# First half unit of weights on GpSimd's DMA queue, and the first k-tile's norm weights from one row

**Profile.** How to read it: one execution, slowest core, us unless ns; L and a number is a source line. 1 busy time by engine, 2 the same in 40 slices (tenths; PEclk the granted TensorE clock), 3 DMA queues, 4 the chain that set the end, 5 groups by cost and what they waited for, 6 DMA issues and landing times.

```text
span 482.3 us, 6678 instructions; the slowest of 8 cores (481.0 to 482.3 us)
## 1 busy us (share of the span) xinstructions
PE 472.9 (98%) x2488; PEld 400.2 (83%) x2488; DVE 337.6 (70%) x556; ACT 301.5 (63%) x485; POOL 56.2 (12%) x39
## 2 busy tenths in 40 slices
PE   7999999999999999999999999999999999999995
PEld 7787899888898888888898888888888787788884
DVE  2579899838645665679344464678786897787895
ACT  3787878734363445563436685876667957758773
POOL 0000000053920000087800000000000000000000
PEclk9999999999999999999999999999999999999999
DMA  6972255000410005000247665736847779556591
GB/s 172 249 248 86 87 172 174 4 1 0 118 58 1 0 1 165 11 0 1 88 122 256 191 179 172 220 129 190 237 152 251 235 201 308 174 161 186 164 288 71
DMA packets 21362, 66.64 MB, mean 138 GB/s; under 512 B 4051, under 2 KB 4435, under 8 KB 20947
## 3 DMA queue, kind: packets, MB, share of 16 engines
q1 hardware_dynamic: 21331, 66.23, 45.1%
HBM read 65.69 MB, written 0.52 MB: 137 GB/s over the span
## 4 chain that ended last, share of the span: by engine, by line
PE 96%; DMA 2%; DVE 1%; ACT 1%; SPq 0%; issue 0%; DVEq 0%; ACTq 0%
PE Z L453 18%; PE Z L455 17%; PE Z L454 17%; PE S L431 5%; PE Z L474 3%; PE Z L476 3%; PE Z L475 3%; PE S L617 3%; PE S L629 2%; DMA x_raw<-in_x 2%; PE Z L584 2%; PE Z L583 2%; PE Z L582 2%; PE S L773 1%; PE S L789 1%; PE S L539 1%
## 5 line engine op out<-in xcount | busy, mean ns | idle before, releaser
L1383 DVE TENSOR_TENSOR w_lo<-w_raw,w_hi 128x1024 fp32r<-128x1024 f32 x107 | 128.0, 1230 | 38.7 <-ACT w_hi L911 38.4
L911 ACT ACTIVATE w_hi<-w_raw 128x1024 fp32r<-128x1024 f32 x107 | 108.9, 1056 | 26.1 <-DMA w_raw<-in_a_in 10.6
L453 PE MATMUL Z<-w_hi,XS 128*128 128x512 f32 x192 | 78.0, 406 | 0.0
L455 PE MATMUL Z<-w_hi,XS 128*128 128x512 f32 x192 | 75.0, 391 | 0.0
L454 PE MATMUL Z<-w_lo,XS 128*128 128x512 f32 x192 | 74.9, 390 | 0.0
L2006 POOL TENSOR_TENSOR E<-E,T 128x512 f32<-128x512 f32 x14 | 23.9, 1707 | 180.6 <-ACT E L1030 180.1
L455 PEld LDWEIGHTS Z<-w_hi,XS 128*128 128x128 f32 x192 | 36.0, 188 | 7.7
L453 PEld LDWEIGHTS Z<-w_hi,XS 128*128 128x128 f32 x192 | 36.2, 188 | 6.4
L454 PEld LDWEIGHTS Z<-w_lo,XS 128*128 128x128 f32 x192 | 36.2, 189 | 6.3
L453 PE MATMUL Z<-w_hi,MHI 128*128 128x512 f32 x64 | 27.8, 434 | 0.0
L1512 DVE TENSOR_TENSOR E<-CW 128x512 f32<-128x512 f32 x28 | 26.8, 998 | 0.0
(11 more groups left out here) (306 smaller groups left out, 1068.6 us busy)
## 6 DMA issues: line engine op xcount, KB each, us to landing
w_raw<-in_a_in SPq DMA_DIRECT2D x39, 512.0 KB, 4.1
w_raw<-in_b_in SPq DMA_DIRECT2D x24, 512.0 KB, 4.5
w_raw<-in_mem_kv SPq DMA_DIRECT2D x16, 512.0 KB, 4.6
w_raw<-in_a_out SPq DMA_DIRECT2D x12, 512.0 KB, 4.4
w_raw<-in_b_out SPq DMA_DIRECT2D x12, 512.0 KB, 5.7
x_raw<-in_x SPq DMA_DIRECT2D x7, 512.0 KB, 14.7
w_raw<-in_kv SPq DMA_DIRECT2D x4, 512.0 KB, 4.5
MT<-in_memt SPq DMA_DIRECT2D x1, 1024.0 KB, 6.1
```

The costliest lines, as they stand in the source:

```text
L453: mm(bank(j), hi(k), wh, start=(n == 0), stop=False)
L455: ins = mm(bank(j), lo(k), wh, start=False, stop=end)
L911: A(w_hi[slot(u)][:, :, :], w_raw[slot(u)][:, :, :], ACT.Copy).then_inc(s_w_hi, 1)
L1383: TT(w_lo[slot(u)][:, :, :], w_raw[slot(u)][:, :, :], w_hi[slot(u)][:, :, :].bitcast(F32), ALU.subtract)\
```

**Old kernel.**

| what | value |
|---|---|
| time, median of 2 executions | 494.38 us (483.95 and 504.81) |
| the profiled execution | 484.12 us |
| its span, slowest core (core 0) | 482.3 us |
| granted TensorE clock of the cores | 0.996 to 1.000 of full |
| TensorE (PE) busy | 472.9 us, 98% |
| VectorE, ScalarE, GpSimd busy | 337.6, 301.5, 56.2 us |
| PE's share of the chain of waits that ended last | 96%; DMA 2% |
| DMA issues on other queues than SyncE's | none |

**Computes.**

```python
xn = rms_norm(h, pre_norm_g[layer])                 # h * rsqrt(mean(h*h) + eps) * g
z  = jnp.einsum('bsd,de->bse', xn, a_w_in[layer])   # layer 0: q, f, i, g, mem q, mem g
...                                                 # HGRN2 mixer + memory attention, output product
h  = h + rms_norm(y, post_norm_g[layer])            # then a second layer, with sliding-window attention
```

**Patch.** SyncE no longer issues the first half unit of weights: GpSimd does, as its first instruction, on its own queue. The second half of x's k-tile 0 becomes SyncE's second transfer and `pre_col` its third. For k-tile 0 a new column `pre_first` is used: ScalarE's queue loads the norm's weights as one row of 2048 on one partition, TensorE multiplies every 16th of it with a one (the row of 128 as stationary operand turns into a column), and VectorE copies the column from PSUM. The warm-up products go from 14 + 2 + 4 to 4 + 2 + 1.

```diff
-WARM = 14
-WARM_PRE = 2
-WARM_X = 4
+WARM = 4
+WARM_TURN = 2
+WARM_X = 1
...
+        pre_first = keep("pre_first", [P, 1])
+        pre_row = at("pre_row", A1 + 4, [P, 2 * KB * P])
...                                              # TensorE
             warm(WARM)
-            pe.wait_ge(s_pre, 16)
-            warm(WARM_PRE)
+            pe.wait_ge(s_pre_row, 16)
+            mm(S[:, 3, 0:2], strided(pre_row[0:1, :], 0, (2 * KB, P)), ones[0:1, 0:2], start=True, stop=True).then_inc(s_pre_turn, 1)
+            warm(WARM_TURN)
             pe.wait_ge(s_xhi_half, 1)
             warm(WARM_X)
...                                              # SyncE
             sp.dma_start(x_raw[:, 0, 0:HALF], t["x0"][0, 0, :, 0, :]).then_inc(s_x_first, 16)
+            sp.dma_start(x_raw[:, 0, HALF:], t["x0"][1, 0, :, 0, :]).then_inc(s_x_in[0], 16)
             sp.dma_start(pre_col[:, :, :], t["pre"]).then_inc(s_pre, 16)
-            sp.dma_start(w_raw[0][:, 0, :], t[src][i][:, 0, :]).then_inc(s_w_first, 16)
-            sp.dma_start(x_raw[:, 0, HALF:], t["x0"][1, 0, :, 0, :]).then_inc(s_x_in[0], 16)
             load_x(1)
...                                              # ScalarE; x_high(0) takes pre_first too
+            act.dma_start(pre_row[0:1, :], t["pre"].rearrange("p l k -> (p l k)").unsqueeze(0)).then_inc(s_pre_row, 16)
             nc.scalar.preload_act_table_set("natural_log_exp_and_others")
-            act.wait_ge(s_pre, 16)
+            act.wait_ge(s_pre_first, 1)
             act.wait_ge(s_x_first, 16)
-            A(XS[:, 0, 0, 0, :], x_raw[:, 0, 0:HALF], ACT.Copy, scale=pre_col[:, 0, 0:1]).then_inc(s_xhi_half, 1)
+            A(XS[:, 0, 0, 0, :], x_raw[:, 0, 0:HALF], ACT.Copy, scale=pre_first[:, :]).then_inc(s_xhi_half, 1)
             act.wait_ge(s_w_first, 16)
             A(w_hi[0][:, 0], w_raw[0][:, 0], ACT.Copy).then_inc(s_w_hi_half, 1)
             x_high(0, HALF)
+            act.wait_ge(s_pre, 16)
             x_high(1)
...                                              # VectorE; x_low(0) takes pre_first too
-            dve.wait_ge(s_pre, 16)
+            dve.wait_ge(s_pre_turn, 1)
+            COPY(pre_first[:, :], S[:, 3, 0:1]).then_inc(s_pre_first, 1)
+            dve.wait_ge(s_pre_first, 1)
...                                              # GpSimd, first of all
+            first, at_ = UNITS[0]
+            nc.gpsimd.dma_start(w_raw[0][:, 0, :], t[first][at_][:, 0, :]).then_inc(s_w_first, 16)
             nc.gpsimd.memset(level_f[1][:, :, :], 0.0).then_inc(s_zero, 1)
```

More of the change, by code:

```diff
@@ L270, in build @@
         s_pre, s_first, s_const = sem("s_pre"), sem("s_first"), sem("s_const")
+        s_pre_row, s_pre_turn, s_pre_first = sem("s_pre_row"), sem("s_pre_turn"), sem("s_pre_first")
         s_x_in = [sem(f"s_x_in{k}") for k in range(KB)]
@@ L926, in x_high @@
                 act.wait_ge(s_x_in[k], 16)
+                scale = pre_first[:, :] if first else pre_col[:, 0, k:k + 1]
                 if not first:
-                    A(xhi[0][:, k, :], x_raw[:, k, 0:HALF], ACT.Copy, scale=pre_col[:, 0, k:k + 1])
-                A(xhi[1][:, k, 0:OWN], x_raw[:, k, HALF:HALF + OWN], ACT.Copy, scale=pre_col[:, 0, k:k + 1])
-                A(xhi[1][:, k, OWN:][:, ::-1], x_raw[:, k, HALF + OWN:], ACT.Copy, scale=pre_col[:, 0, k:k + 1]).then_inc(s_xhi, 1)
+                    A(xhi[0][:, k, :], x_raw[:, k, 0:HALF], ACT.Copy, scale=scale)
+                A(xhi[1][:, k, 0:OWN], x_raw[:, k, HALF:HALF + OWN], ACT.Copy, scale=scale)
+                A(xhi[1][:, k, OWN:][:, ::-1], x_raw[:, k, HALF + OWN:], ACT.Copy, scale=scale).then_inc(s_xhi, 1)
             def x_square(p):
                 A(SQ[:, p], x_raw[:, 2 * p:2 * p + 2, :], ACT.Square).then_inc(s_xsq, 1)
+            act.dma_start(pre_row[0:1, :], t["pre"].rearrange("p l k -> (p l k)").unsqueeze(0)).then_inc(s_pre_row, 16)
             nc.scalar.preload_act_table_set("natural_log_exp_and_others")
-            act.wait_ge(s_pre, 16)
+            act.wait_ge(s_pre_first, 1)
             act.wait_ge(s_x_first, 16)
-            A(XS[:, 0, 0, 0, :], x_raw[:, 0, 0:HALF], ACT.Copy, scale=pre_col[:, 0, 0:1]).then_inc(s_xhi_half, 1)
+            A(XS[:, 0, 0, 0, :], x_raw[:, 0, 0:HALF], ACT.Copy, scale=pre_first[:, :]).then_inc(s_xhi_half, 1)
             act.wait_ge(s_w_first, 16)
@@ L1387, in _ @@
             nc.vector.memset(eps_c[:, :], EPS).then_inc(s_set, 1)
-            dve.wait_ge(s_pre, 16)
+            dve.wait_ge(s_pre_turn, 1)
+            COPY(pre_first[:, :], S[:, 3, 0:1]).then_inc(s_pre_first, 1)
+            dve.wait_ge(s_pre_first, 1)
             def x_low(k, first=0):
                 dve.wait_ge(s_xhi, k + 1)
+                scale = pre_first[:, :] if first else pre_col[:, 0, k:k + 1]
                 for half, a, b in ((0, 0, HALF), (1, 0, OWN))[1 if first else 0:]:
-                    STT(xlo[half][:, k, a:b], x_raw[:, k, half * HALF + a:half * HALF + b], pre_col[:, 0, k:k + 1],
+                    STT(xlo[half][:, k, a:b], x_raw[:, k, half * HALF + a:half * HALF + b], scale,
                         xhi[half][:, k, a:b].bitcast(F32), ALU.mult, ALU.subtract)
-                STT(xlo[1][:, k, OWN:][:, ::-1], x_raw[:, k, HALF + OWN:], pre_col[:, 0, k:k + 1],
+                STT(xlo[1][:, k, OWN:][:, ::-1], x_raw[:, k, HALF + OWN:], scale,
                     xhi[1][:, k, OWN:].bitcast(F32)[:, ::-1], ALU.mult, ALU.subtract).then_inc(s_xlo, 1)
@@ L1405, in _ @@
             dve.wait_ge(s_xhi_half, 1)
-            STT(XS[:, 0, 1, 0, :], x_raw[:, 0, 0:HALF], pre_col[:, 0, 0:1], XS[:, 0, 0, 0, :].bitcast(F32), ALU.mult, ALU.subtract)\
+            STT(XS[:, 0, 1, 0, :], x_raw[:, 0, 0:HALF], pre_first[:, :], XS[:, 0, 0, 0, :].bitcast(F32), ALU.mult, ALU.subtract)\
                 .then_inc(s_xlo_half, 1)
@@ L1410, in _ @@
             x_low(0, HALF)
+            dve.wait_ge(s_pre, 16)
             x_low(1)
```

**Outcome.** Change in run time: +0.61%.

| | before | changed kernel |
|---|---|---|
| median of the executions compared | 484.07 us | 486.96 us |
| ratio | 1 | 1.0061, 95% interval 1.0048 to 1.0074 |
| profiled execution | 484.12 us | 487.18 us |
| its span, slowest core | 482.3 us (core 0) | 485.4 us (core 1) |
| mean of its eight cores' spans | 481.73 us | 484.26 us |

The change makes the kernel slower by 0.6%, about 2.9 us.

The account below looks back on a forecast made before the run. The prediction took TensorE to bound the kernel (98% of the span) and summed 484.12 - 0.9 = 483.2 us, put at 483.3 for spread of executions. The range was 481 to 494, with 0.90 for within 2%.

Parts of the forecast that it names:

- TensorE bounds the kernel, with almost no waits once it has its first operands; the change acts on the first 10 us: Whole kernel: TensorE busy 98% of the span; at the start, the first product at 9.17 should come about 2.2 us earlier.
- the 0.52 at the sums: Sums of squares, kernel before: TensorE had waited 0.52 us for VectorE's last addition when they started at 43.16.
- The weights, issued about a microsecond earlier, should land near 6 us: Kernel start: first half unit of weights, on GpSimd's queue beside the activations instead of third in line, lands near 6 us.
- The row with 31 GB/s: Profile before, 3 to 4 us: the weights' queue was read as mostly idle, 31 GB/s against 358 later.
- The column from the row comes by 4 us and blocks nothing: Kernel start: the column made from a row is there by 4 us and holds nothing up.
- An earlier TensorE only waits longer at the sums of squares, and the end moves by what x moves, 0.9 us: Sums of squares: the earlier start is lost waiting; x's transfers, each issued 0.47 us sooner, gain 0.5 to 1.3 us.
- the strongest counter-case: Kernel start: 7 warm-ups leave TensorE idle at 1.2 GHz, first 24 products take twice their 5.4 us; 488 us, no separate chance.

**Why the prediction was wrong.**

The main cause in the changed kernel's traces is TensorE's clock: the change cut the warm-up products from 20 to 7, the clock had not risen to 2.4 GHz when the real work came, and the first 7 to 14 of them ran 427 ns apart instead of 227. With the 20 warm-ups put back and all else as changed, the first product came at the same time (9.96 and 9.94 us on the mean of the cores) and k-tile 1, the work behind the first 24 products, started 2.36 us earlier. The second cause is the first half unit of weights, which landed later instead of earlier, so that its rounding began 1.44 us later. Part of the two was absorbed: by waits that had been there before between the first product and k-tile 1 (0.82 us, the 6.38 us between them less the 5.56 that the products alone take at the fast clock), and by short waits behind it, among them core 0's at the sums of squares (0.24, the difference of 3.02 us at k-tile 1 and 2.78 at the sums). So 1.45 + 2.40 - 0.82 - 0.24 = 2.8 us at the sums, with 2.40 for the half clock (7.96 less 5.56); in the mean span 2.53 were measured, in the time 2.9 (0.61%).

In the time, which the slowest core sets, the two causes can't be split this way, and putting the warm-ups back alone brought little:

| kernel | time | mean span of the cores |
|---|---|---|
| before, on the chips of these runs | 483.6 us | 481.35 us |
| before, with 7 warm-ups only | 485.0 us | 482.38 us |
| changed, with the 20 warm-ups put back (weights still late) | 486.0 us | 482.22 us |
| changed, with 20 warm-ups and SyncE's old order put back | 483.8 us | 481.58 us |
| changed (beside 484.07 us for before in its own runs) | 486.96 us | 483.94 us |

Both have to be put back. With late weights and 20 warm-ups one or two cores of an execution took about 2 us longer than the rest. In the one trace that caught such a core it was the clock again: TensorE, which had been fast, stood idle for 2.35 us until the weights came, and its granted clock then read 0.50 for about 3 us.

- **"TensorE bounds the kernel, with almost no waits once it has its first operands; the change acts on the first 10 us": right in kind.** Behind the sums of squares nothing moved (439.2 to 439.4 us in either kernel), though the damage reached to 18 us. The waits before k-tile 1 were missed: up to 1.35 us on one core and 0.82 on the mean, more than the 0.52 at the sums that the forecast reckoned with.
- **"The weights, issued about a microsecond earlier, should land near 6 us": wrong.** GpSimd issued them at 1.24 us, SyncE before at 1.65, so 0.4 us was won at the issue. The rest took an idle queue for idle DMA engines: the row with 31 GB/s has the engines busy for 0.48 of the time. Rounding of the weights began at 9.25 us, not 7.81. Moved to GpSimd's queue alone they were rounded at 7.90, so another queue is no gain. The 1.4 us came from the order that went with it: x's second half, 256 KB, was issued directly behind the first. With the norm's column and that half back in their old order, and the warm-ups restored, the weights took 6.3 us from issue to landing instead of 7.9, and the rounding began at 8.25 instead of 9.21. The Trainium skill, "DMA: Bandwidth & Descriptors", section "SWDGE vs HWDGE vs iDMA", says that hardware and software queues feed the same DMA engines and that each engine goes round between them. These times agree with it, though none of them shows the engines' turns.
- **"The column from the row comes by 4 us and blocks nothing": right but for the size.** VectorE copied it at 4.47 us on the slowest core, and ScalarE then waited for x until 5.90; on the other cores the copy began at 3.7 to 4.4.
- **"An earlier TensorE only waits longer at the sums of squares, and the end moves by what x moves, 0.9 us": wrong for seven of the eight cores.** It read core 0, the only one on which TensorE waited at the sums before. On the others VectorE's last addition had ended 0.3 to 4.5 us before TensorE came to them. Nor did this side become earlier: the last addition ended at 41.05 us on the mean of the cores, 40.16 before. The 0.9 us is a gain that no run shows. In the changed kernel the case didn't arise, since TensorE reached the sums 2.8 us later than before.
- **The step that failed the direction: the clock was put down as the strongest counter-case, and the sum left it out.** The counter-case was 7 warm-up products, idle time, 1.2 GHz for the first 24 products and 488 us; it came in kind, at 487. (484.12 + 5.4 - 0.52 would have made it 489.0.) Its size was 2.4 us for k-tile 0 and not 5.4, as the clock rose after 7 to 14 of the 24 products. It should have been the likeliest case, by the profile before alone: 20 warm-ups filled 1.06 to 7.34 us there, and their pace rose from 7 instructions in a microsecond to 11 only between 4 and 5 us. At the slow pace a warm-up product (two instructions) took about 0.29 us, an estimate from these rows, so seven are 2 us of work, where the work before had gone on for about 3.5 us when its pace rose. The traces behind 7 warm-ups, with the loads as before or as changed, show 427 ns to a product, those behind 20 show 227, but for the one core above. The Trainium skill, "TensorE: Matmul & The Clock Gate", section "What's actually happening", has the slow clock as the rest state, which activity lifts. The traces agree.

That the measured 486.96 us lies inside the forecast's range of 481 to 494 owes nothing to its mechanism: the range was long upwards for an execution of 504.81 us seen before.

The rows of the kernel before for that pace, behind the 7 instructions between 3 and 4 us (windows of 1 us, core 0; behind PE's busy time stands the number of its instructions):

```profile
4.00:5.00 1.00, 1.00 (x9) 1.00 (x9) 0.00 (x0) 0.26 (x1) 0.00 (x0) 1.00 0.71 78
5.00:6.00 1.00, 1.00 (x11) 1.00 (x11) 0.43 (x1) 0.46 (x1) 0.00 (x0) 1.00 0.35 51
```

What was argued and not shown: that the cores with a granted clock of 0.994 or 0.995 in the timed executions with 20 warm-ups lost it in the same gap as the one core in which the trace shows it (0.996, 484.0 us). They left no trace. With the weights late, all five timed executions with the old warm-ups and both with them spread had such a core; with 20 warm-ups and the order put back none of ten had. But late weights are not the only way to it: the kernel before had one core at 0.993 and 483.9 to 484.2 us in 3 of its 28 executions beside these runs, and why is open. No run had 7 warm-ups with the old order and the other moved loads kept, so what the late weights alone cost at the slow clock is worked out, not measured.

**What to carry to other kernels.**

Products of ones at the start are no filler to be trimmed to the waits: count until when they keep TensorE busy, look at the pace of the first real products on either side, and move or shorten a load only together with them. A transfer on a second queue was not faster here for being alone on its queue; what changed its landing was the order of the transfers on the first. So change queue and order one at a time. On eight cores the slowest sets the time: look at every core's start before trusting a mean, and at every core's waits before trusting the slowest.

**What the runs showed of the hardware.**

- The granted clock in the profile reads 1.00 from the start of a kernel, also while products of 512 columns are 427 ns apart; in the first 30 us of the eight profiled executions it showed 0.50 only for a clock that had once risen and fell again (12.5 to 15.5 us, in the run with the 20 warm-ups spread). For the first microseconds the pace of the products is the thing to read.
- A clock that was up fell after an idle time of 2.35 us, and the fall shows about 1.5 us after work had begun again. Idle times of 1.83 us before the first product (kernel before, core 0), 2.04 us (the weights alone on GpSimd's queue, core 6) and 2.11 us (20 spread warm-ups, core 7) did not lose it.
- 256 KB issued by GpSimd took 6.2 to 9.5 us from issue to landing in the changed kernel's first microseconds, 8.0 on the mean of the cores (80 packets for 0.26 MB). With the old order of SyncE's transfers, and 20 warm-ups, the mean was 6.3. SyncE's first half unit before took 4.9 to 7.1 us, 6.1 on the mean.
